# Which weight slabs of a decoder layer stay whole: one FFN pair fewer, and the third query slab in place of the sixth

## The edit

Pairs 0, 2, 5, 9 and 14 of H are plain in place of 0, 2, 4, 7, 10 and 13, and Q2 in place of Q5. Q2 is then in the group that TensorE takes together, and Q5 goes through ScalarE. VectorE makes three low parts ahead of the first query result where it made as many as there were free buffers, and takes the results of Q0 to Q3 in one go before it makes more; ScalarE takes Q3 ahead of its next high parts. In the last norm, the matmul of the first blocks' squares stands ahead of the wait for the last block. The store of result blocks 6 and 7 is issued ahead of that of 2 and 3.

```diff
--- before.py
+++ after.py
@@ -67,8 +67,8 @@
 N_IN = len(IN_ORDER)
 KV = [n for n, name in enumerate(SLABS) if name[0] in "KV"]
 
-PLAIN_PAIRS = (0, 2, 4, 7, 10, 13)
-PLAIN = [S_OF[name] for name in ("Q5", "XO7") + tuple(f"H{2 * pair + i}" for pair in PLAIN_PAIRS for i in range(2))]
+PLAIN_PAIRS = (0, 2, 5, 9, 14)
+PLAIN = [S_OF[name] for name in ("Q2", "XO7") + tuple(f"H{2 * pair + i}" for pair in PLAIN_PAIRS for i in range(2))]
 FIRST_SPLIT_KEY = 4
 UNSCALED = [n for n in KV if n >= S_OF[f"K{FIRST_SPLIT_KEY}"]]
 SPLIT = [n for n in range(N_IN, NSLAB) if n not in PLAIN and (n not in KV or n in UNSCALED)]
@@ -94,7 +94,7 @@
 FIRST_TURN = len(SPLIT_SLOT)
 SPLIT_SLOT += [(8, 3, 6, 7, 4, 5, 0, 1, 2)[(i - FIRST_TURN) % (SPLITS + MORE_SPLITS)] for i in range(FIRST_TURN, len(SPLIT))]
 
-LAST_BY_DVE = 2
+LAST_BY_DVE = 6, 7
 LAST_SCALED = 0, 4, 6, 2
 
 
@@ -426,11 +426,11 @@
         once(v_out, v[0:MEM_OUT, 0, :], "v_out_sent")
         for n in range(S_OF["H0"], NSLAB):
             load(n)
-        for n, a in enumerate((0, 4, 2, 6)):
-            if a == 6:
-                sp.wait_ge(sem("ln3_done_by_dve"), LAST_BY_DVE)
-            else:
-                sp.wait_ge(sem("ln3_done"), 2 * n + 2)
+        for a, by_act, by_dve in ((0, 2, 0), (4, 4, 0), (6, 0, 2), (2, 6, 0)):
+            if by_act:
+                sp.wait_ge(sem("ln3_done"), by_act)
+            if by_dve:
+                sp.wait_ge(sem("ln3_done_by_dve"), by_dve)
             once(yT[:, a:a + 2], z[:, a:a + 2], "results")
         sp.wait_ge(sem("states_sent"), 16)
         sp.wait_ge(sem("results"), 16 * (NB // 2))
@@ -699,6 +699,7 @@
             begin(f"D{n}")
             pe.wait_ge(sem(f"ln{n}_late_rows_added"), NB - 2 - FIRST_BLOCKS)
             pe.matmul(ps(f"D{n}")[:, 0:T], inv_d, late_rows, start=True, stop=False)
+            ln_variance(n, (0,))
             pe.wait_ge(*freed(f"{name}{NB - 1}"))
             end(f"D{n}", pe.matmul(ps(f"D{n}")[:, 0:T], inv_d, z[:, NB - 1], start=False, stop=True))
 
@@ -715,7 +716,7 @@
                 filler()
             if n in ALL_BUT_LAST_BY_POOL:
                 ln_shift_of_sum(n, name)
-                ln_variance(n, (0, NB - 1))
+                ln_variance(n, (NB - 1,))
                 return
             for j in range(FIRST_BLOCKS, NB):
                 ln_shift(n, name, j, j + 1)
@@ -770,7 +771,7 @@
         def query(j):
             linear(f"Q{j}", set_b, lambda k: xn[:, k])
 
-        linears([f"Q{j}" for j in range(TOGETHER)], set_b, range(NB), 1, ln_out(1))
+        linears([f"Q{j}" for j in range(TOGETHER)], set_b, range(NB), 1, ln_out(1), lambda k: xn[:, k])
         query(4)
         for j in range(NB):
             pe.wait_ge(*freed(f"K{j}"))
@@ -1081,15 +1082,15 @@
 
         query(0)
         query(1)
+        query(3)
         split_highs_after("V1.3")
-        query(2)
         v_out_of(1, 0)
         v_out_of(1, 1)
         warm(ACT.Exp)
-        query(3)
         query(4)
         split_highs_after("Q0")
         exponents(0)
+        query(5)
         query(6)
         exponents(1)
         query(7)
@@ -1161,7 +1162,7 @@
         for n, two in enumerate(LAST_SCALED):
             act.wait_ge(sem("ln3_scaled"), n + 1)
             for j in (two, two + 1):
-                if j < NB - LAST_BY_DVE:
+                if j not in LAST_BY_DVE:
                     act.activation(z[:, j], z[:, j], ACT.Identity, scale=col("ln3_g", j), bias=col("ln3_b", j)).then_inc(sem("ln3_done"), 1)
 
     @block.gpsimd
@@ -1505,7 +1506,7 @@
         ln_centred_sums(1, "E")
         split_low(2)
         ln_split(1)
-        split_lows_after("V1.2")
+        split_low(3)
 
         Q_SPLIT = [j for j in range(NB) if S_OF[f"Q{j}"] not in PLAIN]
 
@@ -1548,9 +1549,10 @@
         n = HEADS * ST
         query(0)
         query(1)
+        query(2)
+        query(3)
         split_lows_after("V1.3")
-        for j in (2, 3, 4):
-            query(j)
+        query(4)
         maximum(0)
         split_lows_after("Q0")
         query(5)
@@ -1664,7 +1666,7 @@
         dve.wait_ge(sem("ln_recentred"), 6)
         scale_two(2)
         dve.wait_ge(sem("ln3_scaled"), LAST_SCALED.index(6) + 1)
-        for j in range(NB - LAST_BY_DVE, NB):
+        for j in LAST_BY_DVE:
             ts(z[:, j], z[:, j], col("ln3_g", j), col("ln3_b", j), ALU.mult, ALU.add).then_inc(sem("ln3_done_by_dve"), 1)
 
     ctx.close()
```

## What the kernel has to compute

```python
h = x @ w_in + b_in                       # conv value | conv gate | pool input
a, g, p = jnp.split(h, [D_CONV, 2 * D_CONV], axis=-1)
u = a * jax.nn.sigmoid(g)
o_conv, conv_new = conv_branch(u, conv_ctx, ...)   # 31 taps, per-token group norm, silu
o_pool, pool_new = pool_branch(p, pool_ctx, ...)   # trailing means over 2, 4, 8, 16
x = layer_norm(DN_ALPHA * x + concat(o_conv, o_pool) @ w_out, ln1_g, ln1_b)
# cross attention, 4 heads x 256, over 256 memory tokens (K, V of the prompt are computed too)
x = layer_norm(DN_ALPHA * x + softmax(q @ k.T / 16) @ v @ xo_w, ln2_g, ln2_b)
f = jnp.square(jax.nn.relu(x @ w1 + b1)) @ w2 + b2    # 1024 -> 4096 -> 1024
x = layer_norm(DN_ALPHA * x + f, ln3_g, ln3_b)
```

## Baseline

| | |
|---|---|
| time, median of 3 | 258.11 us |
| time of the profiled execution | 258.06 us |
| its span, slowest core (all: 254.9 to 256.3) | 256.3 us |
| TensorE (PE) busy | 241.9 us, 94% |
| VectorE (DVE) busy | 210.6 us, 82% |
| ScalarE (ACT) busy | 159.3 us, 62% |
| GpSimd (POOL) busy | 52.8 us, 21% |
| DMA | 66.71 MB, mean 260 GB/s |
| ACT high parts from the ring, L938 | 70 of 1050 ns |
| DVE low parts from the ring, L1296 | 58 of 1253 ns |

### One profiled run, no edit

The page is one execution under the profiler, slowest core; times in us unless marked ns, Lnnn a source line. Parts: engine busy times, 40 slices in busy tenths (PEclk is TensorE's granted clock), DMA queues, the critical chain, the costliest instruction groups (busy, mean ns, idle before and its releaser), DMA issues.

```text
span 256.3 us, 5486 instructions; the slowest of 8 cores (254.9 to 256.3 us)
## 1 busy us (share of the span) xinstructions
PE 241.9 (94%) x2049; PEld 224.3 (88%) x2049; DVE 210.6 (82%) x448; ACT 159.3 (62%) x312; POOL 52.8 (21%) x82
## 2 busy tenths in 40 slices
PE   6699999999999999999999999999999999999960
PEld 6699998998779988886689999999999999999950
DVE  0199999999887999978756897999799799996733
ACT  2112163757799757876764568788798887667113
POOL 0051000000150326200123671130121001320820
PEclk9999999999999999999999999999999999999996
DMA  6999999995999984829999947965999999994002
GB/s 143 289 317 352 332 344 323 309 329 168 330 310 324 334 256 166 297 56 304 313 292 290 299 145 231 281 230 191 288 338 327 343 339 348 335 293 163 0 0 86
DMA packets 18954, 66.71 MB, mean 260 GB/s; under 512 B 2120, under 2 KB 3272, under 8 KB 18544
## 3 DMA queue, kind: packets, MB, share of 16 engines
q1 hardware_dynamic: 18928, 66.36, 80.6%
HBM read 65.37 MB, written 0.99 MB: 259 GB/s over the span
## 4 chain that ended last, share of the span: by engine, by line
PE 79%; DVE 9%; DMA 4%; ACT 3%; issue 2%; SPq 1%; ACTq 0%; DVEq 0%
PE bank L571 25%; PE bank L575 12%; PE bank L481 8%; PE bank L599 7%; PE bank L503 5%; DMA ring<-slabs_in 4%; DVE w_low L1296 3%; PE bank L496 3%; PE bank L518 2%; PE bank L519 2%; PE bank L525 2%; PE bank L766 2%; DVE v_low L1294 2%; PE bank L499 1%; PE bank L744 1%
## 5 line engine op out<-in xcount | busy, mean ns | idle before, releaser
L938 ACT ACTIVATE w_high<-ring 128x1024 fp32r<-128x1024 f32 x70 | 71.3, 1050 | 10.1 <-DMA ring<-slabs_in 8.8
L1296 DVE SCALAR_TENSOR_TENSOR w_low<-ring,w_high 128x1024 f16<-128x1024 f32 x58 | 71.0, 1253 | 5.0 <-ACT w_high L938 4.0
L571 PE MATMUL bank<-hidden,w_high 128*128 128x264 f32 x256 | 35.5, 290 | 0.0
L571 PE MATMUL bank<-tokens_b,w_high 128*128 128x264 f32 x216 | 34.2, 297 | 0.4 <-DVE tokens_b L1495 0.4
L571 PEld LDWEIGHTS bank<-hidden,w_high 128*128 128x128 f32 x256 | 32.2, 189 | 0.0
L1338 DVE SCALAR_TENSOR_TENSOR conv_sum<-conv_in,par,conv_sum 128x128 f32<-128x128 f32 x105 | 29.9, 346 | 0.3
L571 PEld LDWEIGHTS bank<-tokens_b,w_high 128*128 128x128 f32 x216 | 28.4, 189 | 0.7 <-issue 0.5
L481 PE MATMUL bank<-first_in,ring 128*128 128x162 f32 (+1 forms) x160 | 21.5, 295 | 1.2 <-DMA ring<-slabs_in 1.2
L481 PEld LDWEIGHTS bank<-first_in,ring 128*128 128x128 f32 x160 | 21.3, 189 | 1.4 <-DMA ring<-slabs_in 1.4
L571 PE MATMUL bank<-tokens_a,w_high 128*128 128x264 f32 x120 | 19.3, 296 | 0.0
L575 PE MATMUL bank<-hidden,w_low 128*128 128x132 f16 x256 | 17.8, 221 | 0.0
(11 more groups left out here) (183 smaller groups left out, 472.2 us busy)
## 6 DMA issues: line engine op xcount, KB each, us to landing
ring<-slabs_in SPq DMA_DIRECT2D x94, 512.0 KB, 10.1
kT<-slabs_in SPq DMA_DIRECT2D x8, 512.0 KB, 8.3
v<-slabs_in SPq DMA_DIRECT2D x8, 512.0 KB, 11.1
late_slabs<-slabs_in SPq DMA_DIRECT2D x4, 512.0 KB, 6.0
first_in<-first_rows_in SPq DMA_DIRECT2D x3, 418.0 KB, 7.2
mem<-memT_in SPq DMA_DIRECT2D x1, 1024.0 KB, 20.0
sample_k<-dec_k_in SPq DMA_DIRECT2D x1, 1024.0 KB, 7.8
sample_v<-dec_v_in SPq DMA_DIRECT2D x1, 1024.0 KB, 5.8
```

What stands on the lines that cost most here:

```text
L571: return pe.matmul(ps(name)[:, 0:2 * T], block_of(high_slot(n), k % NB), t[0][:, k].rearrange("p s n -> p (s n)"), start=start, stop=stop)
L938: act.activation(high_slot(n), slab_at(n), ACT.Copy, scale=1.0 if n in UNSCALED else UP).then_inc(sem("w_high_done"), 1)
L1296: stt(low_slot(n), slab_at(n), UP, high_slot(n).bitcast(f32), ALU.mult, ALU.subtract)\
```

## On the chip

Change in run time: +1.1%.

The changed kernel takes 260.97 us (median of 4, 260.67 to 262.23) where the kernel before took 258.02 us in the same comparisons; the ratio is 1.0108, with a 95% interval from 1.0083 to 1.0133. The profiled execution took 262.23 us, its slowest core spans 260.4 us. Ratios compare undisturbed executions only, so a kernel's ratio and its plain median can differ.

What follows compares the result with a forecast made beforehand. TensorE was taken to bound the kernel; gains of 0.65 (H), 0.9 (query waits), 0.2 (variance) and 0.1 us (stores) made 1.85 us, giving 256.26 us; less 0.15 us of gain, 256.4 us, 255.5 to 257.5 in 8 cases of 10.

Steps and rivals of the forecast that it cites:

- the room for two more split slabs on VectorE: VectorE in H: two more high and low parts, some 2.5 us, should fit, low parts being made some 7 us ahead.
- the strongest way to a slower kernel: Start of Y: VectorE and DMA fall behind, TensorE waits; with late first softmax some 2.4 us, 258.7 us; slower: 0.06.
- H's own work: TensorE in H: a plain pair takes 3.60 us, a split one 2.95; one plain pair fewer takes off 0.65 us.
- The query stage: TensorE's waits for Q3's low part, 0.6 us, and before the first scores, 0.3 us, both go: 0.9 us gained.
- The swap of Q2 and Q5 between plain and split: TensorE's work in the queries: it only exchanges a plain slab for a split one, with no gain counted.
- The variance matmuls moved ahead: Last norm: half of 0.46 us of variance matmuls moves ahead of the wait for the last block, about 0.2 us gained.
- the order of the stores: End of the kernel: the reordered stores of result blocks gain perhaps 0.1 us.

## Looking back

### Why the prediction was wrong

Forecast were 256.4 us and a faster kernel; measured was one 1.1% slower, 260.97 us.

**The main cause.** The changed kernel makes TensorE stand still at the start of Y, the FFN's second half, for 2.6 us, waiting for VectorE's low parts of the last hidden blocks (the FFN's activations between its two halves, not its weights). With the five new plain pairs alone put into the kernel before, it was 1.12% slower; with the six old pairs put back into the changed kernel it was 0.19% faster than before. The cause is the order of VectorE's program. A split pair of H, the FFN's first half, is followed there by two weights' low parts for slabs further on, a plain pair by none. Pair 13 was plain and became split, so 2.5 us of weights' low parts that nobody needed soon (made from 199.09 to 201.57 on core 2, first used at 208.10) came between it and the hidden results of pairs 14 and 15, the last things that TensorE needs for the first block of Y. With those two low parts moved behind the hidden ones, and nothing else altered, the changed kernel was 0.45% faster than the kernel before (ratio 0.9955, 0.9928 to 0.9982), and 2.2 of the 2.6 us of standstill were gone.

**The second cause.** On three of eight cores the wait also cost the clock: the granted clock fell from 1.00 to 0.50 (2.4 to 1.2 GHz) for some 3 us, and Y took 51.2 to 51.4 us instead of 49.86. With the waits filled by idle matmuls the clock fell on no core, and the kernel took 259.75 us, ratio 1.0053, in place of 1.0108: 1.4 us, and by the uncertainty of both between 0.5 and 2.3 us. The Trainium skill (TensorE: Matmul & The Clock Gate, "What's actually happening") says that a hardware monitor of how busy the array has lately been gates its clock between these two levels, and that it runs free of the kernel; the trace agrees, in that the filled kernel kept 1.00, and in that cores with the same wait came out differently.

**The step that failed** was the room for two more split slabs on VectorE: "I read low parts as made some 7 us ahead of their use at the end of H, so this should fit". That reading was of the weights' low parts, and with them it went well: in H and Y TensorE waited for none. But VectorE makes a second kind, those of the hidden activations, and these cannot be made ahead. In the kernel before, the last of them was done at 201.58 on core 2, and the first matmul that needs it, the last of fifteen in the first block of Y that begin at 201.28 and take 1.90 us, starts at 203.06. The slack was thus 1.5 us on this core, 0.8 to 1.9 us on the eight, and not 7. The change moved both ends: TensorE comes 1.3 us sooner and the last hidden low part ends 2.7 us later, and 1.3 + 2.7 - 1.5 is 2.5 of the 2.6 us lost. The prediction did name a TensorE waiting at the start of Y as the strongest way to a slower kernel, but for VectorE and DMA falling behind in all, and with a chance of 0.06 for any slower kernel; with the order put right and the same work, the kernel was faster than before. The fall of the clock stood in no term of it. The prediction took VectorE's busy share over 10 us and did not follow its program through the last three pairs.

**H's own work** was right: 0.65 us forecast for one plain pair fewer, 0.63 measured, as H went from 51.97 to 51.34 us.

**The query stage** was forecast at 0.9 us, the two waits of TensorE in it, and gave 0.31. Both waits did go, and the first scores began 7.87 us after the first query matmul in place of 8.89 on core 2. The swap of Q2 and Q5 between plain and split, put at nothing, gave 0.3 us more: from the first scores to the first transposed head TensorE took 6.41 us in place of 6.73, most of it on Q5, which took 1.60 us as a split slab and 1.80 as a plain one. But at the second transposed head a wait of 0.2 us for VectorE's normalised scores had appeared, and later one of 0.3 us for ScalarE's copy of the sample's result. By the starts of the matmuls around them these two cost more, 0.55 and 0.50 us, so that 1.02 + 0.32 - 0.55 - 0.50 leaves 0.29 us on this core. For the second, rows of ScalarE on core 2, before and after:

```profile
126.17 1.06 ACT L938 ACTIVATE w_high<-ring 128x1024 fp32r<-128x1024 f32 x1
127.11 1.06 ACT L938 ACTIVATE w_high<-late_slabs 128x1024 fp32r<-128x1024 f32 x1
128.06 1.05 ACT L1110 ACTIVATE sample_out<-bank 4x512 f32<-4x512 f32 x2
```

```profile
125.01 2.00 ACT L939 ACTIVATE w_high<-ring 128x1024 fp32r<-128x1024 f32 x2
126.91 1.05 ACT L939 ACTIVATE w_high<-late_slabs 128x1024 fp32r<-128x1024 f32 x1
127.85 1.05 ACT L1111 ACTIVATE sample_out<-bank 4x512 f32<-4x512 f32 x2
```

Three high parts now stand ahead of the copy instead of two, so that it starts only 0.21 us sooner (127.85 against 128.06), while TensorE had begun the sample's second pair of heads 1.13 us sooner (125.31 against 126.44). By these rows it is the same kind of fault as in H, on another engine; taking it away was not tried, so this is not shown.

**The end.** The variance matmuls moved ahead were forecast at 0.2 us and gave nothing: the last norm took 4.45 us before and after. On core 2 the start of the variance sum on VectorE did come nearer to the start of the last shift matmuls, 0.95 us behind it in place of 1.06, but a subtraction behind it then took 0.54 us instead of 0.44, beside a subtraction of GpSimd. Whether GpSimd slowed it was not tested:

```profile
248.05 0.49 PE L704 MATMUL bank<-z,con 128*128 128x132 f32 x2 [0.27 <-DVE z L1437]
...
249.00 0.35 DVE L1465 SCALAR_TENSOR_TENSOR rstd<-bank,par,row_sum 128x132 f32<-128x132 f32 x1 [1.01 <-PE bank L683]
...
250.29 0.54 DVE L1459 TENSOR_TENSOR z<-z,mean_shift 128x264 f32<-128x264 f32 x1
```

The stage behind the last norm, where only the order of the stores had changed, was forecast to gain 0.1 us and went from 5.28 to 4.93 us on the middle core. Over all the kernels run it took 5.18 and 5.28 us with the old order of stores and 4.90 to 5.09 with the new one, so the order seems worth between 0.1 and 0.4 us; it was not run alone.

**The sum.** On the middle core -0.3 (queries), -0.6 (H), +2.6 (wait), -0.3 (end), and +1.4 for the clock on the slow cores make +2.8 us; measured were +2.95. What the cores lose or gain before their first query matmul is not in this sum; in the profiled execution the slowest core started its queries 2.6 us after the middle one.

### What to carry to other kernels

An engine that both prepares inputs far ahead and passes on fresh results has two slacks, and the second is the small one: at every change of stage, read how long before its consumer asks for it the last fresh result is done, in the order of that engine's program, not from its busy share. When work is attached to positions of a loop ("after block n make what has room"), altering which blocks are plain also moves work past the end of the stage; check the last few iterations by hand and put what is needed later behind what is needed now. A wait on TensorE in an otherwise full stretch may cost more than its length on some cores, as it did here on three of eight, so the slowest core's time must be compared together with the clock of each core.

### What the runs showed of the hardware

A standstill of 2.6 us in three pieces (1.1, 1.1 and 0.4 us by the starts of the matmuls), in a TensorE that had been busy all the time, came with a granted clock of 0.50 for some 3 us on 3 of 8 cores, in the changed kernel and again with the new pairs alone (cores 0, 4, 6, then 1, 3, 4). It cost 1.3 to 1.5 us there. With the same pieces filled by idle matmuls the clock fell on none of the eight, and the remaining standstill of 0.4 us at the same place, with the low parts moved, brought it down on none either; each is one profiled execution.

The clock was also lower on some cores at the very start: with the old pairs put back, core 2 had 0.89 over the first 15 us, began its queries 1.5 us after the middle core (101.69 against 100.20) and was the slowest at 256.5 us. In the kernel with the waits filled, cores 0, 4 and 7 had 0.89 there and began their queries at 100.83 to 101.57 us, the other five at 99.81 to 100.33. But a late start comes without it too: core 6 of the changed kernel began its queries at 102.52 us at a clock of 1.00. So part of what separates cores with equal stages, a microsecond or two, arises ahead of the queries, and the clock is only part of that.
